# GpSimd instead of VectorE makes every fourth low part of the split weights in the second FFN

## The edit

`pool_pieces(last)` counts GpSimd's pieces up to `last`; `by_pool` asks it whether a piece is GpSimd's. The limit that ended the count at the first piece of the second FFN's up projection is taken away. GpSimd's pieces there are the last of each group of four in the up projection (11) and 5 in the down projection; VectorE leaves those out, and TensorE and the loads wait for GpSimd's count at them. GpSimd's loop already ran to the last piece.

```diff
         def pool_pieces(last):
 
-            return len(range(FIRST["wb"] + POOL_SHARE - 1, min(last + 1, FIRST["up2"]), POOL_SHARE))
+            return len(range(FIRST["wb"] + POOL_SHARE - 1, last + 1, POOL_SHARE))
 
         def by_pool(p):
             return pool_pieces(p) > pool_pieces(p - 1)
```

## What the kernel has to compute

```python
def swiglu(x, w_gu, w_down):
    a, u = jnp.split(x @ w_gu, 2, axis=-1)
    return (jax.nn.silu(a) * u) @ w_down

def ffn_sublayer(x, w_gu, w_down, g, b):
    return layer_norm(ALPHA * x + 0.5 * swiglu(x, w_gu, w_down), g, b)
...
        xp = ffn_sublayer(xp, ffn2_w_gu[l], ffn2_w_down[l], ln_g[l, 2], ln_b[l, 2])
```

## The kernel as it stood

| | |
|---|---|
| time, median of 3 runs (lowest to highest) | 890.53 us (887.0 to 892.47) |
| the profiled execution, slowest core (the cores' spans) | 891.8 us (874.8 to 891.8) |
| TensorE matmul busy | 835.6 us, 94% |
| VectorE busy | 420.7 us, 47% |
| ScalarE busy | 338.5 us, 38% |
| GpSimd busy | 49.1 us, 6% |
| second FFN on TensorE, from the chain of waits | from 787.80 us to 882.99 us |

### Profiler output for the unedited kernel

How to read it: one execution, slowest core, us unless ns; L and a number is a source line. 1 busy time by engine, 2 the same in 40 slices (tenths; PEclk the granted TensorE clock), 3 DMA queues, 4 the chain that set the end, 5 groups by cost and what they waited for, 6 DMA issues and landing times.

```text
span 891.8 us, 13944 instructions; the slowest of 8 cores (874.8 to 891.8 us)
## 1 busy us (share of the span) xinstructions
PE 835.6 (94%) x6028; PEld 734.9 (82%) x6028; DVE 420.7 (47%) x542; ACT 338.5 (38%) x449; POOL 49.1 (6%) x40
## 2 busy tenths in 40 slices
PE   6999999999999999989998999997999997569996
PEld 6999999999999999979877999994675764246653
DVE  4432333323333232248455543555543318669996
ACT  4422222222222221135345232324536327548873
POOL 0000000000000000007000000000013203200000
PEclk9999999999999999998999999999999999879999
DMA  8542232333333333321637221217868826989990
GB/s 216 181 133 86 81 82 86 95 95 96 95 96 95 95 96 95 101 90 48 171 108 238 95 96 59 85 48 215 211 218 263 302 94 210 261 288 323 341 359 26
DMA packets 28805, 133.10 MB, mean 149 GB/s; under 512 B 5100, under 2 KB 10732, under 8 KB 14792
## 3 DMA queue, kind: packets, MB, share of 16 engines
q1 hardware_dynamic: 26152, 123.03, 44.8%
q0 software_dynamic: 2592, 9.18, 3.4%
HBM read 130.77 MB, written 1.43 MB: 148 GB/s over the span
## 4 chain that ended last, share of the span: by engine, by line
PE 84%; DMA 8%; DVE 3%; SPq 2%; ACT 1%; issue 1%; POOL 0%; ACTq 0%
PE ps L354 59%; PE ps L377 14%; DMA ln_rows<-in_ln 3%; PE ps L1327 2%; DMA w_raw<-in_gr 2%; PE ps L1287 2%; DVE w_lo L322 1%; DMA w_raw<-in_kr 1%; SPq L494 1%; PE ps L1215 1%; ACT w_hi L319 1%; PE ps L1162 1%; PE ps L1251 1%; DMA w_raw<-in_wo 1%; PE ps L1206 1%; DMA w_raw<-in_up 1%
## 5 line engine op out<-in xcount | busy, mean ns | idle before, releaser
L322 DVE TENSOR_TENSOR w_lo<-w_raw,w_hi 128x1024 fp32r<-128x1024 f32 x170 | 209.4, 1243 | 213.3 <-ACT w_hi L319 213.0
L319 ACT CAST w_hi<-w_raw 128x1024 fp32r<-128x1024 f32 x176 | 182.7, 1047 | 254.4 <-PE ps L354 206.9
L354 PE MATMUL ps<-xh,w_hi 128*128 128x258 f32 (+1 forms) x1152 | 238.1, 288 | 13.4 <-DVE w_lo L780 8.0
L354 PE MATMUL ps<-xl,w_hi 128*128 128x258 f32 (+1 forms) x1152 | 234.7, 285 | 0.0
L354 PE MATMUL ps<-xh,w_lo 128*128 128x258 f32 (+1 forms) x1152 | 234.7, 285 | 0.0
L354 PEld LDWEIGHTS ps<-xh,w_hi 128*128 128x128 f32 x1152 | 180.9, 192 | 15.1 <-DVE xl L777 8.0
L354 PEld LDWEIGHTS ps<-xl,w_hi 128*128 128x128 f32 x1152 | 181.6, 192 | 0.0
L354 PEld LDWEIGHTS ps<-xh,w_lo 128*128 128x128 f32 x1152 | 180.6, 191 | 0.0
L354 PE MATMUL ps<-hh,w_hi 128*128 128x258 f32 x352 | 71.1, 283 | 0.0
L354 PE MATMUL ps<-hh,w_lo 128*128 128x258 f32 x352 | 71.0, 283 | 0.0
L354 PE MATMUL ps<-hl,w_hi 128*128 128x258 f32 x352 | 71.0, 283 | 0.0
(11 more groups left out here) (240 smaller groups left out, 728.1 us busy)
## 6 DMA issues: line engine op xcount, KB each, us to landing
w_raw<-in_up SPq DMA_DIRECT2D x27, 1024.0 KB, 6.6
w_raw<-in_down SPq DMA_DIRECT2D x17, 1024.0 KB, 6.3
w_late<-in_up SPq DMA_DIRECT2D x15, 1024.0 KB, 15.4
w_late<-in_down SPq DMA_DIRECT2D x6, 1024.0 KB, 16.9
w_raw<-in_ka SPq DMA_DIRECT2D x4, 1024.0 KB, 6.3
w_raw<-in_qa SPq DMA_DIRECT2D x4, 1024.0 KB, 7.0
w_raw<-in_va SPq DMA_DIRECT2D x4, 1024.0 KB, 7.1
w_raw<-in_vr SPq DMA_DIRECT2D x4, 1024.0 KB, 5.2
```

Of the source, the lines that this page charges most:

```text
L319: nc.scalar.copy(high, raw).then_inc(hi_split, 1)
L322: nc.vector.tensor_tensor(low, raw, high.bitcast(F32), ALU.subtract).then_inc(lo_split, 1)
L354: mm = nc.tensor.matmul(ps[:, bank + half, 0:c.stop - c.start], a, m[:, c], start=first and pas == 0, stop=last and pas == 2)
```

## Expected

TensorE alone was taken to bound the second FFN; GpSimd and VectorE's shared path fits in up by 0.05 us, misses in down by 0.06 us five times (0.3 us), plus 2 us for irregular turns: 893 us, range 888 to 901.

## Measured

New time over old: 1.0077, so slower.

| | before | after |
|---|---|---|
| median, 8 runs each (lowest to highest) | 890.75 us (886.04 to 893.55) | 897.25 us (893.14 to 899.87) |
| ratio, 95% interval | | 1.0077 [1.0057, 1.0096] |
| profiled execution, slowest core | 891.8 us | 898.1 us |
| GpSimd busy | 49.1 us, 40 instructions | 92.6 us, 56 instructions |
| the last 108 matmuls of TensorE (18 of the down projection's 22 pieces), with the waits in them | 24.96 us | 32.32 us |

A forecast was written before the change was run, and what follows sets the result against it.

The forecast's parts named there:

- the sum: Second FFN: shared path 5.61 us per four pieces, 0.3 us lost in the down projection, 2 us added for irregular turns: 893 us.
- way to slower: Second FFN: handing over saves nothing, each turn costs 6.14 us, 0.48 us over TensorE's group; 16 turns add 8 us: 898.5 us.
- VectorE's relief gains nothing: Second FFN: TensorE alone bounds it and waits for no low part, so the change can only hold or lose.
- GpSimd and VectorE take turns and do not run side by side: Second FFN: subtractions from SBUF exclude each other; four pieces need 5.61 us, against TensorE's 5.66 in up and 5.55 in down.
- So the order holds: Second FFN: GpSimd's high part comes some 3.1 us after its last one, while VectorE is in the third low part.
- irregular turns: Second FFN: 2 us added to the forecast because the shared path has nearly no slack.

## Looking back

### Why the prediction's direction held and its size did not

The main cause of the 6.5 us: one GpSimd subtraction, for the 16th of the 22 pieces of the down projection, had to let three VectorE subtractions pass, because the first half of the final norm had made VectorE late. It took 6.21 us instead of 2.41. TensorE, which needed that piece first, stood 3.06 us and on the slowest core then ran at half clock for 6.01 us (2.78 us more). With one wait added that lets GpSimd go before the second of the three, the last 18 pieces of the down projection fell from 32.32 to 27.67 us, against 24.96 before the change. Forecast were 893 us, in a range from 888 to 901; the kernel took 897.25. That lies in the range, but no term of the sum gives it: and its way to slower priced turns that cost nothing, so that the size fell inside the range is luck.

- **VectorE's relief gains nothing: right.** The prediction held that TensorE waits for no low part in the second FFN, so that only losses are possible. With eleven pieces of the up projection taken off VectorE, and nothing else changed, the kernel took 887.67 us beside 888.34, no gain clear of noise.
- **GpSimd and VectorE take turns and do not run side by side: right, to the digit in the up projection.** Per four pieces, the prediction put VectorE's three subtractions 3.35 us behind GpSimd's end, and the trace shows 807.39 against 804.04. With GpSimd's 2.26 us that made 5.61 us for four pieces against TensorE's 5.66. It fits: the groups took 5.54 and 0.12 us as before, and with GpSimd in the up projection only the kernel kept its time, ratio 0.9986 [0.9973, 1.0000]. The Trainium skill states the exclusion in "SBUF — State Buffer", section "Who interferes with whom": a VectorE instruction with two inputs from SBUF contends with a GpSimd instruction that reads SBUF, and the lock is exclusive. The trace agrees: three VectorE subtractions begun at 802.75 under GpSimd's took 4.64 us and ended 3.35 us after it.
- **"So the order holds" in the down projection: wrong, and this is the step that failed.** The prediction took GpSimd's piece to come to its turn while VectorE is in the third low part, in every group alike. It gave that projection 0.06 us of loss per turn, 0.3 us in all, and 2 us for irregular turns; it lost 7.36 us on the profiled core. What was left out is that VectorE also runs the first half of the final norm in the middle of it, 0.68 and 0.69 us, and comes out of it so late that each of its next three subtractions finds its high part ready, and no gap is left for GpSimd. Moving these two operations behind the last low part brought the kernel to 889.73 us beside 888.34, ratio 1.0020 [1.0002, 1.0038], while the same move without GpSimd did nothing (0.9992 [0.9953, 1.0030]).
- **A waiting GpSimd does not get in between subtractions that follow each other without a gap.** This was not in the sum. GpSimd's subtraction began at 870.15, the first of VectorE's three at 870.68, the second at 871.80, and all three went first. The same section of the Trainium skill says that issue order decides who blocks; for the second and third subtraction the trace shows otherwise, and the measurement decides. What kept GpSimd out from 870.15 to 870.68, when VectorE ran the norm's statistics, is open.
- **The clock was not in the sum.** Between 871.00 and 876.40 us TensorE was busy 2.27 of 5.40 us, and from 876.40 to 882.10 us the granted clock was 0.50. On six of the eight cores the 42 matmuls behind the gap took 11.16 to 12.63 us, on the other two 9.89; one of these two had waited as long (2.91 us idle, the other 1.78), so the gap does not always cost the clock. With the gap cut to 0.68 us of idle time, the clock stayed at 1.00. That the loss of the clock follows from the gap is read from these runs together and was not tried by itself. "TensorE: Matmul & The Clock Gate" of the Trainium skill, Part 1, says that activity is what releases the throttle; the rows of the slowest core agree, where the clock fell behind idle time.
- **Smaller losses that the prediction missed as well.** One is 0.85 us ahead of the 8th piece of the down projection. ScalarE makes its high part only after the last hidden part, which waits for TensorE's transposes until 856.82; VectorE's 1.23 us behind that cost nothing before, GpSimd's 2.50 us do. It remains with the norm's two operations moved, where 0.77 us ahead of the 20th piece come to it. Their causes are read from the chain of waits and were not tested alone.
- **The prediction's way to slower came near the total by another way.** By it handing over saves nothing, each turn of four pieces costs 6.14 us, 0.48 more than TensorE needs, and 16 turns 8 us. In the up projection eleven turns cost nothing. Its last words, that lost order between the engines would add more, are what happened, in one turn.

### What to carry to other kernels

Two engines that exclude each other can fill their shared path almost wholly (here 5.61 of 5.66 us) and cost nothing, as long as each gets its turn in the order in which the consumer needs the results; check the stretches in which other work is put into one engine's row, not only the mean turn. When one engine must not lose its turn, tie the order down with a semaphore: one wait won back 4.65 of 7.36 us here. Look at the granted clock behind a gap of TensorE too: here it took 2.78 us on top of a gap of 3.06.

### What was not expected of the hardware

- Turns change hands almost without loss. GpSimd's subtraction takes 2.41 us alone and ends 2.21 us after the VectorE subtraction that it waited for (874.15 to 876.36).
- VectorE keeps its turn over a row of subtractions without a gap: 3.47 us for three, while GpSimd's had stood ready since 870.15. A gap of 0.93 us between two of them, in the run with the norm's operations moved, was enough for GpSimd to get in.
